# Attention's q and k norms: root per tile as a power on GpSimd, turns behind each tile, weights and tables in two transfers

### What is the reference?

```python
D_MODEL = SEQ = 1024; DEPTH = 2
ATTN_Q_HEADS, ATTN_KV_HEADS, ATTN_HEAD_DIM = 8, 2, 64

def rms_norm(x, g):
    xf = x.astype(jnp.float32)
    y = xf * lax.rsqrt(jnp.mean(xf * xf, axis=-1, keepdims=True) + EPS)
    return (y * g.astype(jnp.float32)).astype(x.dtype)
...
        h = rms_norm(x, norm_g[layer])
        z = h @ w_in[layer]
        qa, ka, va, ga, qr, kr, vr, gr, gm = split_columns(z)
        qa = rms_norm(qa.reshape(b, s, ATTN_Q_HEADS, ATTN_HEAD_DIM), attn_q_norm[layer])
        ka = rms_norm(ka.reshape(b, s, ATTN_KV_HEADS, ATTN_HEAD_DIM), attn_k_norm[layer])
        qa = apply_axial_rope(qa, cos_a, sin_a)
        ka = apply_axial_rope(ka, cos_a, sin_a)
        va = va.reshape(b, s, ATTN_KV_HEADS, ATTN_HEAD_DIM)
        oa = block_attention(qa, ka, va)
        ya = (jax.nn.silu(ga) * oa) @ w_branch_attn[layer]
        ...
```

### What was edited?

Mean and root are taken for one tile at a time by two GpSimd instructions, the root as a power of -0.5. VectorE's `norms` goes; it rotates tile t - late after the outputs of tile t, with late = 2 for j = 0 and 1 for j = 1, and splits the tile before it. TensorE turns tile t - late - 2 between the halves of the projection of tile t. The last turns stand behind the first late + 2 gate halves. ScalarE's order follows. Norm weights come expanded from the host in one transfer and the two tables in one, with j = 1 as soon as the last values product of the visit before is done, rather than at the end of its phase. GpSimd's loop over j is written out.

```diff
+LATE = (2, 1)
...
+        minus_half = sb(ctx, "minus_half", [GRP + 1])
...
(SyncE)
-                                sp.wait_ge(phase_end, L * PH_L + j * 3)
-                            for c in range(2):
-                                sp.dma_start(ctA[:, c], rope_a[:, c]).then_inc(b_tab, 16)
-                            for hh in range(GRP):
-                                sp.dma_start(gqk[:, hh * HD:(hh + 1) * HD], qn[bass.ds(L, 1), :].to_broadcast([P, HD])).then_inc(b_tab, 16)
-                            sp.dma_start(gqk[:, GRP * HD:], kn[bass.ds(L, 1), :].to_broadcast([P, HD])).then_inc(b_tab, 16)
+                                sp.wait_ge(pv_done, L * (KVH * 2 * T) + j * (2 * T))
+                            sp.dma_start(gqk[:], qkn[bass.ds(L, 1), :].to_broadcast([P, QK_W])).then_inc(b_tab, 16)
+                            sp.dma_start(ctA[:], rope_a).then_inc(b_tab, 16)
...
(GpSimd)
-                with pool.Fori(0, KVH) as j:
+                for j in range(KVH):
+                    for t in range(T):
+                        bt = L * (KVH * T) + j * T + t
+                        o = slice(t * (GRP + 1), (t + 1) * (GRP + 1))
+                        pool.wait_ge(b_ssum, bt + 1)
+                        nc.gpsimd.tensor_scalar(ss[:, o], ss[:, o], 1.0 / HD, EPS, ALU.mult, ALU.add).then_inc(b_ms, 1)
+                        pool.wait_ge(b_ms, bt + 1)
+                        nc.gpsimd.tensor_tensor(rs[:, o], ss[:, o], minus_half[:], ALU.pow).then_inc(b_rs, 1)
                     pool.wait_ge(b_proj, L * (KVH * T) + j * T + T)
...
(TensorE)
+                    if t >= LATE[0] + 4:
+                        pe.wait_ge(b_qT, L * (KVH * T) + t - LATE[0] - 3)
+                        pe.wait_ge(b_kT, L * (KVH * T) + t - LATE[0] - 3)
...
-                        elif j == 0:
-                            pe.wait_ge(h_lo, L * (2 * T) + 2 * (T - 2 + t) + 2)
...
                         for part in range(2):
...
-                        if t >= 5:
-                            turn(t - 5)
-                    for i in range(5):
+                            if part == 0 and t >= late + 2:
+                                turn(t - late - 2)
+                    for i in range(6):
                         gate(i // 2, i % 2)
-                        turn(i + 3)
-                    gate(2, 1)
+                        if i < late + 2:
+                            turn(T - 2 - late + i)
...
(ScalarE)
+                        if t >= late + 1:
+                            hi_parts(t - late - 1)
+                        if t >= late + 2:
+                            keep_q(t - late - 2)
                         outputs(t)
-                        if t >= 4:
-                            hi_parts(t - 4)
-                        if t >= 5:
-                            keep_q(t - 5)
...
(VectorE)
-                    def norms(i):
-                        if i == 0:
-                            dve.wait_ge(b_tab, lj * (16 * (3 + GRP)) + 16 * (3 + GRP))
-                            V.tensor_scalar(gqk[:, 0:GRP * HD], gqk[:, 0:GRP * HD], HD ** -0.5, None, ALU.mult).then_inc(b_gain, 1)
-                        a, b = ((0, 3), (3, 6), (6, T))[i]
-                        n = GRP + 1
...
-                        V.tensor_scalar(ss[:, a * n:b * n], ss[:, a * n:b * n], 1.0 / HD, EPS, ALU.mult, ALU.add).then_inc(newton, 1)
...
-                        rsqrt(a * n, b * n, nw + 1)
+                    def gain():
+                        dve.wait_ge(b_tab, lj * 32 + 32)
+                        V.tensor_scalar(gqk[:, 0:GRP * HD], gqk[:, 0:GRP * HD], HD ** -0.5, None, ALU.mult).then_inc(b_gain, 1)
+                        dve.wait_ge(b_gain, lj + 1)
...
+                        dve.wait_ge(b_z, bt + 1)
+                        dve.wait_ge(b_rs, bt + 1)
                         V.tensor_tensor(z, z, rs[:, t * (GRP + 1):(t + 1) * (GRP + 1)].rearrange("p (h o) -> p h o", o=1)
...
                         outputs(t)
-                        if t == 2:
-                            norms(0)
-                            rotate(0)
...
+                        if t == late:
+                            gain()
+                        if t >= late + 1:
+                            split(t - late - 1)
+                        if t >= late:
+                            rotate(t - late)
+                    if late == 2:
+                        split(5)
+                        rotate(6)
                     split(6)
                     rotate(7)
+                    gate(0)
                     split(7)
                     gate(1)
                     gate(2)
```

More of the change, by code:

```diff
@@ L108, with build @@
 IN_W = (0, 1, 3, 5)
-def build(nc, x, gains, w_in, qn, kn, decays, gn_w, w_a, w_r, w_o,
+def build(nc, x, gains, w_in, qkn, decays, gn_w, w_a, w_r, w_o,
           ident, rope_a, rope_r, dist, idx, xs, ys, out):
@@ L151, in build @@
         ss4 = sb(ctx, "ss4", [2 * T])
-        sb(ctx, "fill_up", [8])
+        minus_half = sb(ctx, "minus_half", [GRP + 1])
         with ExitStack() as pu:
@@ L233, in build @@
             "b_gate", "b_tanh", "b_gated", "b_norm", "b_cos", "b_sin", "b_rot", "b_hi", "b_lo", "b_tr", "b_qT", "b_kT"))
+        b_half, b_ms, b_rs = map(sem, ("b_half", "b_ms", "b_rs"))
         s_done, s_max, s_exp, s_rcp, p_norm, p_tr, p_hi, p_lo = map(sem, (
@@ L551, in _ @@
             held[pool] = pool.alloc_register("held_pool")
+            nc.gpsimd.memset(minus_half[:], -0.5).then_inc(b_half, 1)
+            pool.wait_ge(b_half, 1)
             def place(pos):
@@ L856, in turn @@
                         last.then_inc(b_tr, 1)
+                    late = LATE[j]
                     for t in range(T):
@@ L1262, in _ @@
                             square_row(5 + 2 * t)
+                        if t >= late + 1:
+                            hi_parts(t - late - 1)
+                        if t >= late + 2:
+                            keep_q(t - late - 2)
                         outputs(t)
-                        if t >= 4:
-                            hi_parts(t - 4)
-                        if t >= 5:
-                            keep_q(t - 5)
[L1268 to L1272, removed]
+                    if late == 2:
+                        keep_q(4)
+                        hi_parts(5)
                     hi_parts(6)
                     keep_q(5)
-                    gate(1)
+                    gate(0)
                     hi_parts(7)
                     keep_q(6)
-                    keep_q(7)
+                    if late == 2:
+                        gate(1)
+                        keep_q(7)
+                    else:
+                        keep_q(7)
+                        gate(1)
                     gate(2)
@@ L1579, in rsqrt @@
                 dve.wait_ge(newton, base + 10)
-            NW_0, NW_L = 24, 24 + 11 * (3 * KVH + RH)
+            NW_0, NW_L = 24, 24 + 11 * RH
             def mean_square(a, b, squares, nw):
@@ L1685, in outputs @@
                                         ALU.subtract).then_inc(b_free, 1)
-                    def norms(i):
-                        if i == 0:
-                            dve.wait_ge(b_tab, lj * (16 * (3 + GRP)) + 16 * (3 + GRP))
-                            V.tensor_scalar(gqk[:, 0:GRP * HD], gqk[:, 0:GRP * HD], HD ** -0.5, None, ALU.mult).then_inc(b_gain, 1)
-                        a, b = ((0, 3), (3, 6), (6, T))[i]
-                        n = GRP + 1
-                        nw = NW_0 + L * NW_L + j * 33 + 11 * i + 24
-                        dve.wait_ge(b_ssum, lj * T + b)
-                        V.tensor_scalar(ss[:, a * n:b * n], ss[:, a * n:b * n], 1.0 / HD, EPS, ALU.mult, ALU.add).then_inc(newton, 1)
-                        dve.wait_ge(newton, nw + 1)
-                        rsqrt(a * n, b * n, nw + 1)
-                        dve.wait_ge(b_z, lj * T + b)
+                    def gain():
+                        dve.wait_ge(b_tab, lj * 32 + 32)
+                        V.tensor_scalar(gqk[:, 0:GRP * HD], gqk[:, 0:GRP * HD], HD ** -0.5, None, ALU.mult).then_inc(b_gain, 1)
                         dve.wait_ge(b_gain, lj + 1)
@@ L1758, in _ @@
                                 norm_x(L, t + 3)
-                        if t == 7:
-                            split(3)
                         outputs(t)
-                        if t == 2:
-                            norms(0)
-                            rotate(0)
[L1765 to L1783, removed]
+                        if t == late:
[4 more added lines that the diff above has]
+                            rotate(t - late)
+                    if late == 2:
+                        split(5)
+                        rotate(6)
                     split(6)
                     rotate(7)
+                    gate(0)
                     split(7)
@@ L1929, in norms @@
                     dve.wait_ge(c_mv, c0 + T)
-                    nw = NW_0 + L * NW_L + h * 11 + 11 * (3 * KVH) + 24
```

(3 more changed lines are left out.)

### Where does the old version spend its time?

One profiled execution on the slowest core, in us unless ns is written; L12 is line 12 of the kernel. 1 busy time (PEld: TensorE's weight loads), 2 busy tenths in 40 slices (PEclk: granted clock), 3 DMA queues, 4 the chain that ended last, 5 costly groups with the idle time before them and its releaser, 6 DMA issues.

```text
span 1847.4 us, 30201 instructions
## 1 busy us (share of the span) xinstructions
PE 1755.8 (95%) x10592; PEld 1556.1 (84%) x10592; DVE 1264.8 (68%) x2626; ACT 801.0 (43%) x1791; POOL 672.2 (36%) x581
## 2 busy tenths in 40 slices
PE   6999999999999999998989999999999999999986
PEld 5887878899999888887787888889999998888875
DVE  6789678725543387769986876795345544867798
ACT  4478448722123243334344873683222223433333
POOL 0157227624233323223601771484224322232240
PEclk9999999999999999999999999999999999999998
DMA  7000000011011323224130001001011023222322
GB/s 270 24 12 13 28 23 24 25 46 47 23 34 35 131 70 96 81 93 157 46 118 24 24 1 50 12 13 47 24 46 45 27 88 114 71 78 86 131 80 92
DMA packets 136665, 113.08 MB, mean 61 GB/s; under 512 B 16480, under 2 KB 115040, under 8 KB 136544
## 3 DMA queue, kind: packets, MB, share of 16 engines
q1 hardware_dynamic: 134144, 106.20, 18.0%
q10 hardware_dynamic: 2400, 5.31, 0.8%
HBM read 90.52 MB, written 20.97 MB: 60 GB/s over the span
## 4 chain that ended last, share of the span: by engine, by line
PE 73%; DVE 16%; ACT 4%; issue 4%; DMA 2%; POOL 1%; SPq 0%; DVEq 0%; ACTq 0%; POOLq 0%
PE ps L758 17%; PE ps L760 17%; PE ps L759 17%; PE ps L894 5%; PE ps L883 4%; PE ps L907 3%; PE ps L909 3%; DVE xh L2173 2%; PE ps L1000 2%; DVE pT_lo L1804 2%; PE ps L984 1%; DVE nmx L1796 1%; DVE lsum L2151 1%; DVE us L1905 1%; ACT pp L1289 1%
## 5 line engine op out<-in xcount | busy, mean ns | idle before, releaser
L758 PE MATMUL ps<-w_hi,hT_hi 128*128 128x256 f32 (+1 forms) x1280 | 391.1, 306 | 13.0 <-DVE hT_lo L1669 4.4
L760 PE MATMUL ps<-w_hi,hT_lo 128*128 128x256 f32 (+1 forms) x1280 | 376.5, 294 | 0.0
L759 PE MATMUL ps<-w_lo,hT_hi 128*128 128x256 f32 (+1 forms) x1280 | 376.3, 294 | 0.0
L758 PEld LDWEIGHTS ps<-w_hi,hT_hi 128*128 128x128 f32 x1280 | 244.9, 191 | 17.9 <-DVE hT_lo L1669 6.1
L759 PEld LDWEIGHTS ps<-w_lo,hT_hi 128*128 128x128 f32 x1280 | 245.3, 192 | 0.3
L760 PEld LDWEIGHTS ps<-w_hi,hT_lo 128*128 128x128 f32 x1280 | 244.6, 191 | 0.0
L612 POOL TENSOR_SCALAR pp<-pp,rrc 128x1024 f32<-128x1024 f32 x128 | 144.0, 1125 | 161.0 <-DVE rrc L1809 155.1
L1804 DVE TENSOR_TENSOR pT_lo<-ps,pT_hi 128x512 fp32r<-128x512 f32 x256 | 164.2, 682 | 24.4 <-ACT pT_hi L1300 22.9
L558 POOL TENSOR_SCALAR w_hi<-raw 128x1024 fp32r<-128x1024 f32 x65 | 69.1, 1063 | 286.2 <-PE ps L760 250.0
L894 PE MATMUL ps<-idf,pp 128*128 128x128 f32 x1024 | 141.5, 278 | 18.4 <-DVE pT_lo L1804 12.3
L1796 DVE TENSOR_REDUCE nmx<-ps 128x1 f32<-128x1024 f32 x128 | 154.4, 1206 | 2.6 <-PE ps L883 2.6
(11 more groups left out here) (215 smaller groups left out, 4106.8 us busy)
## 6 DMA issues: line engine op xcount, KB each, us to landing
raw<-w_in SPq DMA_DIRECT2D x167, 256.0 KB, 3.2
xs<-xh SPq DMA_DIRECT2D x2, 4096.0 KB, 16.2
ys<-y_st SPq DMA_DIRECT2D x32, 256.0 KB, 2.1
hb<-ys SPq DMA_DIRECT2D x16, 512.0 KB, 4.4
xh<-xs SPq DMA_DIRECT2D x8, 1024.0 KB, 7.4
raw<-w_a SPq DMA_DIRECT2D x16, 256.0 KB, 3.2
raw<-w_r SPq DMA_DIRECT2D x16, 256.0 KB, 3.3
w<-w_o SPq DMA_DIRECT2D x4, 1024.0 KB, 6.1
```

Of the source, the lines that this page charges most:

```text
L758: nc.tensor.matmul(outp, ah, bh, start=(start and i == 0), stop=False)
L759: nc.tensor.matmul(outp, ah, bl, start=False, stop=False)
L760: last = nc.tensor.matmul(outp, al, bh, start=False, stop=(stop and i == len(pairs) - 1))
```

### How long did it take before?

| | before |
|---|---|
| time, median of 3 runs | 1848.42 us (1846.0 to 1848.89) |
| profiled execution: time, span | 1849.25 us, 1847.4 us |
| busy share TensorE / VectorE / ScalarE / GpSimd | 95% / 68% / 43% / 36% |
| granted TensorE clock, mean | 0.989 |

### What happened to the run time?

New time over old: 0.9976, so close to no change.

The kernel takes 1846.01 us (median of 21 runs, 1841.93 to 1847.52) after the change and 1849.39 us before it in the same series (21 runs). The medians lie 3.4 us apart; the ratio over all runs is 0.9976, 95% interval 0.9969 to 0.9983, so the change is faster by about 0.2%. A gain of 22 us was forecast, in a range of 1817 to 1838 us. The runs after the change fall into two groups, eight from 1841.93 to 1843.27 us and thirteen from 1844.89 to 1847.52 us, and the profiled one (1846.60 us) is of the second.

A forecast was written before the change was run, and what follows sets the result against it. TensorE, busy 95% of the span, was taken to set the pace, held up by late turns. Four waits of 4.8 us (19 us) plus 2 to 3 us with j = 0 made about 22 us: 1826 us, range 1817 to 1838.

The forecast's parts named there:

- six gate halves and five turns lose 4.8 us a visit to a late turn: First visit, gates to first scores: the work needs 19.3 us but takes 24.1; 4.8 us go to VectorE's split and slow matmuls.
- turn 7, 12.5 us behind the last projection: Behind the fourth gate half, where VectorE needs about 10 us: the 4.8 us come back four times, 19 us.
- the visits with j = 0 gain 1 to 1.5 us in the projections: VectorE's shorter step 2 in the visits with j = 0 gives 1 to 1.5 us each, 2 to 3 in all.
- early weights with j = 1 let the rotations keep pace: With j = 1 weights land before the first rotation, not at 215.8 us, mostly letting rotations keep pace; no separate gain given.
- The rival, that the power on GpSimd costs 6 us a tile: Mean and root on GpSimd, eight tiles 48 us against roughly 41: 7 us lost a visit, 1876 us; chance of slower 0.07.

### Why was the prediction wrong?

The main cause: the wait that the change was to remove, of TensorE's turn behind the gate halves for VectorE's split, stayed. It was 2.8 us in each of the four visits before and 2.25 to 2.55 us after, with matmuls at the lower clock level behind it (granted clock 0.92 over the second visit's gates). What held it after the change was the fill, GpSimd's rounding of the second gate weight, which lies on the rotation and the split that the turn needs: these took 3.99 us there instead of 1.73. With the fill cut to 16 columns (the rest of that rounding left out) the wait in the second visit fell from 2.55 to 0.37 us and the kernel took 1832.67 us instead of 1846.01; 11.9 us of the difference lie in the four visits.

Step by step:

- **That six gate halves and five turns lose 4.8 us a visit to a late turn** was read rightly. The cause was taken too narrowly. With the fill cut in the kernel before the change the long wait fell from 2.8 to 1.4 us and the time from 1849.54 to 1843.19 us, so half of that wait was the collision with the fill, not VectorE's roots and rotations.
- **That turn 7, 12.5 us behind the last projection, leaves VectorE enough time, so that 4.8 us come back four times**, is the step that failed. It judged the last turn, which indeed did not wait in the first visit (with j = 1 it stands behind the third gate half, not the fourth). The turn that binds is the one behind the second gate half, some 6 us after the last projection; and VectorE's instructions were counted at their usual length, where a rotation's tail and a split took 3.99 us instead of 1.73 beside the fill. The tail from first gate to first scores went from 23.9 us (68.17 to 92.1) to 22.7 (64.28 to 86.94) in the first visit, with one turn fewer in it. At the 2.83 us of a gate half and the 0.47 us of a turn, six halves and the four turns left need 18.9 us, so that of the 4.8 us only 1.0 came back.
- **That the visits with j = 0 gain 1 to 1.5 us in the projections** was too little: in the first visit the gates began at 64.28 instead of 68.17 us, 3.9 us earlier, although one turn more came ahead of them. TensorE's waits there for VectorE's low parts of h fell from 3.6 to 0.8 us. In the third visit 1.9 us less lay between the first turn of h and the gates.
- **That early weights with j = 1 let the rotations keep pace** missed ScalarE's new order. The weights came early (first rotation at 204.68 instead of 218.30 us), but the step grew from 4.73 to 5.48 us, since the copies of an older tile stood ahead of the new tile's squares and the two engines ran in turns. With the squares first in the j = 1 visits alone the step was 4.99 us and the kernel took 1839.13 us. Altering the order in all visits gave nothing: with j = 0 two turns of h then waited 2.3 us each for ScalarE's stores, and the kernel stayed at 1846.43 us.
- **The rival, that the power on GpSimd costs 6 us a tile**, did not come: mean and root take 1.8 us a tile, and VectorE waited for them 0.2 us in all. Their price came another way. GpSimd takes the last tile's root ahead of the fill, so the fill began about 4 us behind the last projection (68.02 us, the projection done at 64.28), where it had begun with the first gate half before (68.21 and 68.17). Whether a fill placed elsewhere would spare the rotation was not tested.

With both obstacles out of the way, the fill cut and the squares first in the j = 1 visits, the kernel took 1829.03 us, 20.0 us less than before. That this is close to the 22 us of the forecast does not bear out its mechanism: the forecast left the fill where it was, and this kernel leaves out a part of the work. The change as written reached 3.4 us.

One loss lies outside the visits. From the second visit's first scores to the second layer's first turn of h the kernel before took 663.1 us and the changed kernel 665.5, so that of a lead of 2.9 us 0.5 was left (922.71 before, 922.16 after). Ahead of that turn VectorE's root sequence for that layer's first tiles ran beside GpSimd's fills, in the changed kernel:

```profile
912.24 0.66 DVE L1590 SCALAR_TENSOR_TENSOR nt<-rs 128x4 f32<-128x4 f32 x1
912.93 0.97 DVE L1592 TENSOR_TENSOR nt<-nt,ss 128x4 f32<-128x4 f32 x1
913.94 0.16 DVE L1594 SCALAR_TENSOR_TENSOR rs<-nt,rs 128x4 f32<-128x4 f32 x1
```

From the start of this root sequence to the turn's input VectorE needed 6.5 us (911.54 to 918.06), before 3.9 (914.55 to 918.40). An earlier start alone does not explain it. With the fill behind the projections cut and the squares first, the stretch began at 248.0 us and took 663.2 when the squares came first in all visits, and began at 247.8 us and took 665.6 when they came first with j = 1 alone. What goes with the longer time is GpSimd's third fill of that layer: in the three traces with 665.5 or 665.6 us it starts right behind the second (at 912.85 us in the changed kernel), in the five with 663.0 to 663.2 us only after a wait of 1.4 us for TensorE. What decides between the two is not shown. Each kernel has one trace, so a difference of some 2.4 us between two of them can be of this kind and owe nothing to the edit.

### What carries over to other kernels?

When a change moves work, look up what the other engines do at the new place, and what stood behind the new work on its own engine: here GpSimd's fill came to stand behind the last root and on the rotation that the chain needed. Check the first wait of a series of turns, not the last, and count its work at the length it has beside its neighbours. When a stage is pulled closer, reread the order of every engine in it: whatever waits for the older tile should not stand ahead of what starts the newer one, unless something else needs it first. And before a difference of a few us between two traces is put down to an edit, split it by stages: a part of it can lie where the edit changes nothing.

### What did the runs show of the hardware?

A GpSimd fill of full tiles stretched many of VectorE's instructions with two inputs in SBUF, the on-chip memory: 0.49 to 0.89 us for 128x320, 0.28 to 0.81 for 128x128, and 0.16 to 0.97 for 128x4. Not each one: a 128x320 product at 238.45 us in the kernel before took 0.50 in the midst of a fill. A reduction with one input kept its length beside the same fill (second visit, fill from 235.73 to 240.5 us):

```profile
237.17 0.83 DVE L1739 TENSOR_TENSOR qs<-rta,qs 128x128 fp32r<-128x128 f32 x1
237.92 0.47 DVE L1681 TENSOR_REDUCE ss<-sq 128x5 f32<-128x320 f32 x1
```

The Trainium skill says it so: on its page "SBUF — State Buffer", section "Who interferes with whom", a VectorE instruction with two SBUF inputs contends with a GpSimd instruction that reads SBUF, and one with at most one SBUF input, outside the modes in which it uses two ports for one tensor, does not. The trace agrees for these two rows: 0.83 us instead of 0.28 with two inputs, 0.47 beside the fill and 0.49 elsewhere for the reduction. A scalar instruction with one input (128x4, the start of the root sequence) did take 0.66 us beside a fill, at 914.55 in the kernel before, against 0.17 for the others of its size; no row shows in which mode it ran.

GpSimd's own instructions varied too, and little: in the second visit of the changed kernel its power of 128x5 took 1.18 us at 202.83, beside a reduction, and 1.49 us at 209.42, where a rotation's first product had begun 0.02 us before it:

```profile
202.83 1.18 POOL L613 TENSOR_TENSOR rs<-ss,minus_half 128x5 f32<-128x5 f32 x1
...
209.42 1.49 POOL L613 TENSOR_TENSOR rs<-ss,minus_half 128x5 f32<-128x5 f32 x1
```

With the squares first in the j = 1 visits alone it took 1.17 us at 232.95, although a split (from 233.03) and a rotation followed within that time. So such an instruction beside it does not always lengthen it; which order of starts does was not isolated.

A wait of 2.5 us cost more than itself: behind the 2.55 us in which TensorE stood idle in the second visit of the changed kernel, the granted clock was 0.54 from 243.54 to 247.20 us, mostly the 1.2 GHz level, and a 128x512 matmul shows 0.63 us instead of 0.39. The gate half in that stretch took 4.40 us (243.54 to 247.94) instead of the 2.83 of the first one in the first visit before the change. From 247.50 us on the granted clock was 1.00 again, the 2.4 GHz level. Behind the wait of 0.37 us with the fill cut it stayed at 1.00.
